# State chain of an RWKV-7 layer: three waits and orders changed on TensorE, ScalarE and GpSimd

## What was changed

TensorE waits for the key norm's maximum ahead of the last state product alone, instead of ahead of all of them. ScalarE makes a level's gate piece between the evacuations of the inverse's two halves, instead of behind both. GpSimd makes `SAX` ahead of the end of the norm, and waits for `xt2_ready` (raised by the seed, L1345) before it.

```diff
 # TensorE, end of an iteration
                     pe.wait_ge(vx_ready, j + 1)
-                    if ahead(t):
-                        pe.wait_ge(kkmax_ready, n + 2)
                     for lo, hi, dst in ((1, 9, bank[1][:, 0:NSEQ * C]), (0, 1, bank[3][:, 4 * C:5 * C])):
+                        if lo == 0 and ahead(t):
+                            pe.wait_ge(kkmax_ready, n + 2)
                         heads(lambda r: dst[r], lambda r: TK[m][0][r, CHUNKS - 1, :], lambda r: SAX[r, lo:hi, :], stop=False)
                         mm = heads(lambda r: dst[r], lambda r: TK[m][1][r, CHUNKS - 1, :], lambda r: VX[r, lo:hi, :], start=False)
 # ScalarE, level s_
                     if inverse:
                         x_evac(s_, 0)
-                        x_evac(s_, 1)
-                    if finish and s_ == 4:
-                        act.wait_ge(scaled, t - 1)
-                        activation(YY[par_], YY[par_], ACT.Identity, ...).then_inc(affine, 1)
                     if operands and s_ == 0:
                         act.wait_ge(z_mm, n + 1)
                         activation(DEC[:, 0:TOK], bank[7][:, 0:TOK], ACT.Tanh, ...).then_inc(z_left, 1)
                     ...   # the pieces of levels 1 (L1005), 2 (L1010) and 3 (L1013)
+                    if inverse:
+                        x_evac(s_, 1)
+                    if finish and s_ == 4:
+                        act.wait_ge(scaled, t - 1)
+                        activation(YY[par_], YY[par_], ACT.Identity, ...).then_inc(affine, 1)
 # GpSimd
+                if chain:
+                    pool.wait_ge(sa_ready, CHUNKS * j + CHUNKS)
+                    if operands:
+                        pool.wait_ge(xt2_ready, n + 1)
+                    copies(SAX, SA).then_inc(sax_ready, 1)
                 if finish:
                     pool.wait_ge(affine, t - 1)
                     steps.done(nc.gpsimd.tensor_tensor(YY[par_], YY[par_], r_all[:, t - 2, :], ALU.add))
                     steps.wait()
                     nc.gpsimd.tensor_tensor(r_all[:, t - 2, :], YY[par_], k_all[:, t - 2, :], ALU.mult).then_inc(out_ready, 1)
-                if chain:
-                    pool.wait_ge(sa_ready, CHUNKS * j + CHUNKS)
-                    copies(SAX, SA).then_inc(sax_ready, 1)
```

More of the change, by code:

```diff
@@ L994, in iteration @@
                         x_evac(s_, 0)
-                        x_evac(s_, 1)
-                    if finish and s_ == 4:
-                        act.wait_ge(scaled, t - 1)
-                        activation(YY[par_], YY[par_], ACT.Identity, scale=par("lnw", t - 2), bias=par("lnb", t - 2)).then_inc(affine, 1)
                     if operands and s_ == 0:
@@ L1014, in iteration @@
                             .then_inc(kr_ready, 1)
+                    if inverse:
+                        x_evac(s_, 1)
+                    if finish and s_ == 4:
+                        act.wait_ge(scaled, t - 1)
+                        activation(YY[par_], YY[par_], ACT.Identity, scale=par("lnw", t - 2), bias=par("lnb", t - 2)).then_inc(affine, 1)
                     if chain and s_ == CHUNKS - 1:
```

## The computation

```python
def wkv7_scan(S0, r, w, k, v, a_in, b_in):
    def step(S, inp):
        r_t, w_t, k_t, v_t, a_t, b_t = inp
        sa = jnp.einsum('bhvk,bhk->bhv', S, a_t)
        S = S * w_t[:, :, None, :] + sa[..., None] * b_t[:, :, None, :] + v_t[..., None] * k_t[:, :, None, :]
        y = jnp.einsum('bhvk,bhk->bhv', S, r_t)
        return S, y
    ...

def rwkv_mixer(h, shift_prev, S0, v_first, p, j):
    ...
    kk = heads(k * p['rwkv_kk'][j])
    kk = kk / jnp.maximum(jnp.sqrt(jnp.sum(kk * kk, axis=-1, keepdims=True)), 1e-12)
    k = k * (1.0 + (a - 1.0) * p['rwkv_ka'][j])
    rh, kh, vh, ah = heads(r), heads(k), heads(v), heads(a)
    S, y = wkv7_scan(S0.astype(f32), rh, heads(decay), kh, vh, -kk, kk * ah)
    mean = jnp.mean(y, axis=-1, keepdims=True)
    var = jnp.mean(jnp.square(y - mean), axis=-1, keepdims=True)
    yn = ((y - mean) * lax.rsqrt(var + GN_EPS)).reshape(B, T, D)
    yn = yn * p['rwkv_lnw'][j].astype(f32) + p['rwkv_lnb'][j].astype(f32)
    bonus = jnp.sum(rh * kh * p['rwkv_rk'][j].astype(f32), axis=-1, keepdims=True) * vh
    out = ((yn + bonus.reshape(B, T, D)).astype(h.dtype) * g) @ p['rwkv_wo'][j]
```

## The kernel as it stood

| | |
|---|---|
| median of 3 runs | 2791.84 us |
| profiled execution, its span | 2789.8 us |
| PE busy (matmul) | 2634.1 us, 94% |
| DVE busy | 1644.8 us, 59% |
| ACT busy | 1302.3 us, 47% |
| POOL busy | 499.0 us, 18% |
| stretch of the steady state chain, 1420 to 1775 us: PE busy | 332.94 of 355 us |
| granted TensorE clock in that stretch | 1.00 |

### Profiler output for the unedited kernel

The page is one execution under the profiler, slowest core; times in us unless marked ns, Lnnn a source line. Parts: engine busy times, 40 slices in busy tenths (PEclk is TensorE's granted clock), DMA queues, the critical chain, the costliest instruction groups (busy, mean ns, idle before and its releaser), DMA issues.

```text
span 2789.8 us, 68006 instructions
## 1 busy us (share of the span) xinstructions
PE 2634.1 (94%) x25416; PEld 2537.0 (91%) x25416; DVE 1644.8 (59%) x2737; ACT 1302.3 (47%) x1995; POOL 499.0 (18%) x806
## 2 busy tenths in 40 slices
PE   3899999999999879999899999889999999999997
PEld 2899999999999879999777777779999999999997
DVE  7766546664466487533465656435766456654664
ACT  1566434443344355433455555534666344433442
POOL 4222102220022300000012221222222012200222
PEclk7999999999999989999999999989999999999999
DMA  3554444444444544444101010044554545454544
GB/s 115 168 163 160 159 158 153 160 154 158 157 159 138 181 135 148 157 158 164 47 26 38 26 38 26 23 164 160 166 165 159 172 159 164 158 170 161 165 145 141
DMA packets 113711, 378.13 MB, mean 136 GB/s; under 512 B 12080, under 2 KB 22960, under 8 KB 113328
## 3 DMA queue, kind: packets, MB, share of 16 engines
q1 hardware_dynamic: 113584, 376.26, 40.8%
HBM read 363.61 MB, written 12.60 MB: 135 GB/s over the span
## 4 chain that ended last, share of the span: by engine, by line
PE 90%; DVE 5%; ACT 2%; issue 1%; POOL 0%; DVEq 0%; DMA 0%; ACTq 0%; POOLq 0%
PE bank L552 26%; PE bank L554 25%; PE bank L553 25%; PE bank L661 11%; DVE pext L1396 1%; PE bank L632 1%; DVE inv L1345 1%; DVE h_lo L1197 0%; PE bank L788 0%; PE bank L797 0%; PE bank L616 0%; PE bank L849 0%; DVE gram L1344 0%; DVE gram L1343 0%; ACT kp L1013 0%
## 5 line engine op out<-in xcount | busy, mean ns | idle before, releaser
L1147 DVE TENSOR_TENSOR wlo<-raw,whi 128x1024 fp32r<-128x1024 f32 (+1 forms) x672 | 801.9, 1198 | 666.9 <-ACT whi L872 646.5
L552 PE MATMUL bank<-h_hi,whi 128*128 128x290 f32 (+1 forms) x3520 | 1060.4, 301 | 41.3 <-DVE h_lo L1173 26.3
L872 ACT ACTIVATE whi<-raw 128x1024 fp32r<-128x1024 f32 (+1 forms) x672 | 689.8, 1033 | 830.5 <-PE bank L554 821.6
L554 PE MATMUL bank<-h_hi,wlo 128*128 128x290 f32 (+1 forms) x3520 | 1057.6, 300 | 0.0
L553 PE MATMUL bank<-h_lo,whi 128*128 128x290 f32 (+1 forms) x3520 | 1056.6, 300 | 0.0
L552 PEld LDWEIGHTS bank<-h_hi,whi 128*128 128x128 f32 x3520 | 668.5, 190 | 44.5 <-issue 30.5
L553 PEld LDWEIGHTS bank<-h_lo,whi 128*128 128x128 f32 x3520 | 669.0, 190 | 0.1
L554 PEld LDWEIGHTS bank<-h_hi,wlo 128*128 128x128 f32 x3520 | 668.9, 190 | 0.0
L552 PE MATMUL bank<-act_hi,whi 128*128 128x304 f32 (+1 forms) x1376 | 410.2, 298 | 0.9 <-DVE act_lo L1256 0.9
L554 PE MATMUL bank<-act_hi,wlo 128*128 128x304 f32 (+1 forms) x1376 | 410.5, 298 | 0.0
L553 PE MATMUL bank<-act_lo,whi 128*128 128x304 f32 (+1 forms) x1376 | 409.8, 298 | 0.0
(11 more groups left out here) (210 smaller groups left out, 3024.5 us busy)
## 6 DMA issues: line engine op xcount, KB each, us to landing
raw<-W_all SPq DMA_DIRECT2D x648, 512.0 KB, 3.3
raw<-W_all SPq DMA_DIRECT2D x32, 192.0 KB, 3.2
wkv_out<-sout SPq DMA_DIRECT2D x16, 288.0 KB, 2.2
l<-L_all SPq DMA_DIRECT2D x16, 256.0 KB, 2.8
s<-wkv_st SPq DMA_DIRECT2D x16, 256.0 KB, 2.9
x<-xT SPq DMA_DIRECT2D x4, 608.0 KB, 5.9
x_spill<-x SPq DMA_DIRECT2D x1, 2432.0 KB, 7.2
x<-x_spill SPq DMA_DIRECT2D x1, 2432.0 KB, 9.7
```

Of the source, the lines that this page charges most:

```text
L552: mm_(acc, wh, xh, start=first, stop=False)
L554: return mm_(acc, wl, xh, start=False, stop=last)
L872: activation(WHI[q][:, 0:n], RAW[q][:, 0:n], ACT.Copy).then_inc(whi_ready, 1)
L1147: tt(WLO[q][:, 0:n], RAW[q][:, 0:n], WHI[q][:, 0:n].bitcast(f32), ALU.subtract).then_inc(wlo_ready, 1)
```

## A guess before measuring

The prediction took TensorE to bound the state chain. Waits of 9.7 (seed), 8.7 (maximum) and 1.4 us (gates), plus about 1 us at the chain's end, came off 2791.8 us, giving 2771.0 us, between 2766.0 and 2782.0.

## Timing with the edit

The kernel now needs 1.1% less time.

| | before | after |
|---|---|---|
| median | 2792.09 us (4 runs, 2791.37 to 2792.53) | 2760.22 us (4 runs, 2758.54 to 2760.89) |
| ratio, 95% interval | | 0.9887 (0.9874 to 0.9900) |
| span of the profiled execution | 2789.8 us | 2759.1 us |
| PE busy | 2634.1 us | 2625.5 us |
| one iteration of the steady chain | 28.38 us | 26.13 us |

The kernel became 31.9 us faster, 1.1%. The forecast was 2771.0 us, in a range from 2766.0 to 2782.0: the direction was right and the size too small.

A forecast was written before the change was run, and what follows sets the result against it.

The forecast's parts named there:

- That TensorE is the bound and that the gain lies in its waits: State chain: TensorE works nearly without a gap, so the change is worth what it takes from TensorE's three recurring waits.
- That VectorE's seed is slow because GpSimd's copy runs beside it: Seed, 1323 ns as a rule, 491 at least: with SAX held behind it, it ends about 0.8 us earlier, covering the wait.
- That the copy would be just in time, with 0.2 us to spare: GpSimd's held-back SAX copy runs from about 1519.0 to 1520.4; TensorE, 0.7 us early, wants it at about 1520.6.
- The sum: Waits in the state chain: 9.7 + 8.7 + 1.4 = 19.8 us, plus about 1 us at the chain's end, giving 2771.0 us.
- The gates: Level 3's 0.63 us gate piece no longer delays the right-hand side; half of 2.7 us counted, 1.4 us.
- The chain's end: At the end of the state chain GpSimd makes SAX ahead of the norm: about 1 us gained.
- That a late copy could make it slower: Held-back copy meets VectorE's next instructions, takes 3.5 us for 1.40; products 0.45 us later in 13 iterations, 2798 us; slower: chance 0.03.

## Review

### Why the change gained more than was forecast

**The main cause.** TensorE bounds the state chain, and in every full iteration it stood still at three places while another engine finished: for VectorE's start matrix of the inverse (the seed, slowed by a GpSimd copy), for the key norm's maximum, and for ScalarE's right-hand side behind a gate piece. The change removed the three. In the steady part the iteration went from 28.38 to 26.13 us, 2.25 us in each of twelve, 27 of the 30.7 us by which the span fell; 2.4 us more came in the two iterations ahead of them. Each part alone, put into the kernel before, was worth 10.5 us (the wait for the maximum moved), 6.6 us (the gates moved) and 13.4 us (GpSimd's copy moved and held), 30.5 us together against 31.9 us measured for the whole. The granted clock was 1.00 in the steady part before and after, so the gain is no matter of the clock.

**That TensorE is the bound and that the gain lies in its waits: right.** All three recurring waits went, and little of the time was taken back: 0.36 us idle per iteration before the gram products and 0.05 us at the state products.

**That VectorE's seed is slow because GpSimd's copy runs beside it: right.** With the copy held behind it the seed takes 0.49 us in every iteration instead of 1.32, and with the copy moved and held alone it does too. The 0.8 us by which the seed was to end sooner was too little: the VectorE product ahead of it, held by GpSimd's end of the norm before, went from 0.70 to 0.49 us as well, so that the seed ended 1.04 us sooner as counted from the products over `v_rows` (0.39 us after their start for 1.43). A wait that costs 0.91 us goes away whole only for that. The kernel with GpSimd's wait for the seed left out shows it from the other side: the copy then ran beside VectorE's product for `ar`, which went from 0.47 to 1.42 us, and the kernel was back at 2791.64 us. Hence the wait counts for more than the order: with the norm's end put ahead of the copy and the wait kept, the time was 2764.69 us, which gives up 3.5 to 4.5 us. The Trainium skill, page "SBUF — State Buffer", section "Summary: rules for kernel authors", says that when a VectorE instruction has two SBUF inputs while the GpSimd instruction reads SBUF, the second to issue is blocked until the first ends; the traces agree: `ar`, two SBUF inputs, began 0.09 us after the copy of 1.19 us and ended 0.32 us after it, while the mask product over 512 columns with one input in PSUM (L1343 before the change) took 0.68 us beside GpSimd's norm as it did without.

**That the copy would be just in time, with 0.2 us to spare: nearly.** It ended at 1484.99 and TensorE began its products at 1485.05. The products began on time, 0.52 us after the sums, but took 0.91 us to hand over instead of the 0.85 us of the kernel in which only the wait for the maximum was moved; there is no slack left.

**The sum, 9.7 us for the seed, 8.7 for the maximum and 1.4 for the gates: this step failed.** With 1 us at the chain's end it gave 2771.0 us, and 2760.22 us was measured. It took the idle time in TensorE's wait rows as the price of a wait. The starts of the products show 0.91 us per seed where 0.74 us idle was shown, and 0.83 us per maximum where 0.67 us was. The missing 0.16 to 0.17 us each was readable beforehand: 20 such products in a row last 0.75 us by the row but hand over after 0.58 us when nothing waits, and four sums last 0.68 us but hand over after 0.52 us. A row's end is that much beyond the moment at which the next could start, and the first 0.16 to 0.17 us of the wait hides there as busy time. Products right behind the wait for the seed were 0.05 us slower too. At these prices the terms become about 11.4 us (0.95 us in the twelve full waits for the seed), 10.8 us (0.83 us in 13) and, with the gates below, 6.3 us (0.45 us in 14). The sign of it in the sums: of the 29.6 us won over the same work, 10.9 us were PE busy, with no product removed. The Trainium skill, page "Perfetto Trace Analysis", section "Tensor Engine Instruction (MATMUL, LD_WEIGHTS)", says that a product's end in the profile is estimated and not observed; these traces fit it, as a row of products ends 0.17 us after the next has begun.

**The gates were the worst of it.** The inverse is made in levels 0 to 4, and between their products stand those of one chunk of the chain each, for which ScalarE evacuates a right-hand side. The forecast counted the one wait of 0.2 us per iteration that had a row, and gave half of it away to VectorE. But ScalarE's gate pieces delayed the right-hand side in levels 1 to 4, and all but the last of these delays vanished, wholly or but for some hundredths, under the hidden 0.16 us, so that no row named them. From the start of the last inverse products ahead of it to the start of the right-hand side's product it took 0.52, 0.46, 0.52 and 0.62 us in levels 1 to 4 before, and 0.40, 0.40, 0.28 and 0.28 us after, 0.75 us in all. Level 4, before and after:

```profile
1513.47 0.43 PE L661 MATMUL bank<-inv,gram 64*64 64x64 f32 x8
...
1514.09 0.33 PE L661 MATMUL bank<-rhs,inv 64*64 64x64 f32 x4 [0.19 <-ACT rhs L983]
```

```profile
1478.24 0.43 PE L661 MATMUL bank<-inv,gram 64*64 64x64 f32 x8
...
1478.53 0.33 PE L661 MATMUL bank<-rhs,inv 64*64 64x64 f32 x4
```

The new wait for VectorE's `ar`, 0.36 us idle, took part of that back, as the forecast had allowed; net it was 0.45 us per iteration, where 0.1 us was counted. Moved alone, the gate pieces gave 6.6 us, where 1.4 us was counted.

**The chain's end, about 1 us: right.** Of the 30.7 us of span, 29.6 us had been won when the last iteration with operands reached its gate products (1779.72 before, 1750.10 after), and 1.1 us came after that. The cause is the one that was named: TensorE had waited 1.8 us for the copy there, behind both halves of the norm's end, and after the change the copy was ready before TensorE came to it. With the norm's end put ahead of the copy again that wait of 1.8 us was back. Its products came 2.0 us sooner; not all of it reached the end of the kernel, and in the 49 us behind those gate products the granted clock was 0.78 for 0.82 before.

**That a late copy could make it slower: it did not happen**, but the way in which the gain can be lost is close by. Without the wait for the seed the copy came too early, not too late, and cost all 31.4 us.

### What to carry to other kernels

Price a wait of TensorE by the distance from start to start of the products around it, less what the same products take where nothing waits; idle time in a row was too little by the tail of the last product (0.16 to 0.17 us here), and delays shorter than that tail had no row at all. Before moving work to or on GpSimd, list VectorE's instructions whose inputs all lie in SBUF and look for one whose longest duration is a multiple of its shortest; place GpSimd's work where VectorE reads from PSUM, with a wait if need be, even if GpSimd could begin sooner.

### What was not expected of the hardware

- An early start can cost more than a late one. Left free to start, GpSimd's copy of 1.19 us held a VectorE product of 0.47 us to 1.42 us, beside the norm's end behind it two small copies (5 and 8 columns) took 0.88 us together for 0.25, and a product 1.00 us for 0.49, and TensorE waited 1.96 us.
- After four of twelve such waits the granted clock of TensorE fell for part of a stretch (0.84 from 1487 to 1498 us), with 20 products taking 2.40 instead of 1.26 us; in every other kernel measured here the steady part, with recurring waits of 0.75 us at most, had a granted clock of 1.00. Why it fell after these four and not after the other eight stays open.
